# GpSimd makes both parts of LoRA weights and divides attention weights; three attention steps inside the query products

## The diff under test

- LoRA weights: GpSimd makes both the high and the low part; ScalarE made the high part before. ScalarE squares the context during the first eight mixes; TensorE sums the squares after the hidden products. The copy `GPART` comes after mix 12, and the two sigmoids earlier; the sigmoid's table is loaded at mix 1.
- Group norm: the root and the reciprocal come before the first weight split; two scalings instead of three come before the first low part.
- Attention: the exponentials are divided on GpSimd before the transpose; the spread of reciprocals, the copy `OR` and the product `TO` are gone; ScalarE writes the high part of the outputs from PSUM and VectorE the low part. Sink terms and reciprocals are made for one step instead of two. There are four score buffers instead of three, and transposes come three steps behind the scores instead of two.
- Steps 0 to 2 are put between the last query products (after blocks 5, 6 and 7 of the second half).

The diff, cut to its core:

```diff
         FOLD_ORDER = (0, 1, 3, 2)
+        AHEAD = 3
...
             for n in range(CB):
                 plain_part(n)
-            act.wait_ge(in_c, 16 * 10)
+                if n == 1:
+                    act.activation(small[:, 94:95], small[:, 0:1], ACT.Sigmoid).then_inc(al.sem, al.step())
+                if 2 <= n < 6:
+                    if n == 2:
+                        act.wait_ge(in_ctx, 16)
+                    for kb in (2 * n - 4, 2 * n - 3):
+                        act.activation(CSQ[kb][:], CXF[:, kb, :], ACT.Square).then_inc(al.sem, al.step(("csq", kb)))
             for n in range(CB, 2 * CB):
                 plain_part(n)
-                if n % 2 == 0:
-                    weight_hi(("w", "a", "ga", "gb")[(n - CB) // 2])
-                if n == 8:
-                    act.wait_ge(in_ctx, 16)
-                if n < 12:
-                    for kb in (2 * n - 16, 2 * n - 15):
-                        act.activation(CSQ[kb][:], CXF[:, kb, :], ACT.Square).then_inc(al.sem, al.step(("csq", kb)))
-            act.wait_ge(pl.sem, pl.at(("hid", "g")))
-            act.activation(GPART[:], PB[1][:], ACT.Copy).then_inc(al.sem, al.step("gpart"))
+                if n == 12:
+                    act.activation(GPART[:], PB[1][:], ACT.Copy).then_inc(al.sem, al.step("gpart"))
+            act.activation(hidg0[:], PB[0][:], ACT.Sigmoid).then_inc(al.sem, al.step("hidg0"))
             for n in range(2 * CB, 3 * CB):
                 plain_part(n)
-                if n == 2 * CB + 4:
-                    act.activation(hidg0[:], PB[0][:], ACT.Sigmoid).then_inc(al.sem, al.step("hidg0"))
+                if n == 2 * CB + 2:
                     act.wait_ge(pl.sem, pl.at("gsum"))
                     act.activation(hidg1[:], PB[1][:], ACT.Sigmoid).then_inc(al.sem, al.step("hidg"))
+                if n == 2 * CB + 4:
                     hidden_hi("ga", "hidg0")
                     hidden_hi("gb", "hidg")
 
...
             dg, pg = STEP["dve_gn"], STEP["pe_gn"]
-            split_hi(UWO)
             act.wait_ge(pg.sem, pg.at("var"))
             act.activation(KNI[:, EARLY:T], PB[7][:, EARLY:T], ACT.Sqrt, scale=1.0 / HD, bias=small[:, 1:2]).then_inc(ag.sem, ag.step("root"))
+            split_hi(UWO)
             split_hi(UWO + 1)
...
-            query_squares(1)
-            query_root(1)
             NT = 32
-            SPLIT_AT = {1: UBO + 3, 16: UBO + 4, 24: UBO + 5, 32: UBO + 6}
-            for i in range(NT + 4):
-                if 2 <= i < NT + 2:
-                    k = i - 2
+            SPLIT_AT = {4: UBO + 3, 16: UBO + 4, 24: UBO + 5, 32: UBO + 6}
+
+            def attention_step(i):
+
+                if 3 <= i < NT + 3:
+                    k = i - 3
                     act.wait_ge(pa.sem, pa.at(("tr", k)))
                     if k >= 3:
                         act.wait_ge(pa.sem, pa.at(("pv", k - 3)))
                     act.activation(PTR[k % 3][:], PB[6][:], ACT.Copy).then_inc(aat.sem, aat.step(("ptr", k)))
-                if i >= 5 and i % 2 == 1:
-                    p = (i - 5) // 2
-                    act.wait_ge(pa.sem, pa.at(("bc", p)))
-                    if p >= 2:
-                        act.wait_ge(da.sem, da.at(("to", p - 2)))
-                    act.activation(OR[p % 2][:], PB[7][:, 0:256], ACT.Copy).then_inc(aat.sem, aat.step(("o", p)))
+                if i >= 6 and i % 2 == 0:
+                    p = (i - 6) // 2
+                    act.wait_ge(pa.sem, pa.at(("pv", 2 * p + 1)))
+                    act.activation(hidh[:, p // 2, pair_half(p)], PB[7][:, pair_half(p)], ACT.Copy).then_inc(aat.sem, aat.step(("hi", p)))
                 if i < NT:
                     st = stats(i // 2)
                     for par in range(2):
                         c = 2 * (i % 2) + par
                         act.wait_ge(da.sem, da.at(("nm", i, par)))
-                        pb = S1[i % 3][:, par * 256:(par + 1) * 256]
+                        pb = S1[i % 4][:, par * 256:(par + 1) * 256]
                         act.activation(pb, pb, ACT.Exp, scale=-1.0, bias=st[:, c:c + 1], accum_out=st[:, 4 + c:5 + c]).then_inc(aat.sem, aat.step(*([("e", i)] if par else [])))
-                    if i % 2 == 1:
-                        act.wait_ge(da.sem, da.at(("sink", i // 2)))
-                        act.activation(st[:, 8:12], st[:, 8:12], ACT.Exp).then_inc(aat.sem, aat.step(("exp", i // 2)))
+                    c = 2 * (i % 2)
+                    act.wait_ge(da.sem, da.at(("sink", i)))
+                    act.activation(st[:, 8 + c:10 + c], st[:, 8 + c:10 + c], ACT.Exp).then_inc(aat.sem, aat.step(("exp", i)))
                 if i in SPLIT_AT:
                     split_hi(SPLIT_AT[i])
+
+            for i in range(AHEAD):
+                attention_step(i)
+            query_squares(1)
+            attention_step(AHEAD)
+            query_root(1)
+            for i in range(AHEAD + 1, NT + 5):
+                attention_step(i)
             act.activation(small[:, 94:95], small[:, 0:1], ACT.Sqrt).then_inc(aat.sem, aat.step())
             split_hi(UBO + 7)
...
             pg, ag = STEP["pe_gn"], STEP["act_gn"]
-            split_lo(UWO)
             dve.wait_ge(ag.sem, ag.at("root"))
             dve.reciprocal(KNI[:, EARLY:T], KNI[:, EARLY:T]).then_inc(dg.sem, dg.step("gni"))
+            split_lo(UWO)
             split_lo(UWO + 1)
...
-            for cb in range(1, 4):
-                scaled(cb)
+            scaled(1)
+            scaled(2)
             gn_lo(0)
-            for cb in range(4, CB):
+            for cb in range(3, CB):
                 scaled(cb)
...
-            queries(1)
...
-            SPLIT_AT = {2: UBO + 2, 3: UBO + 3, 17: UBO + 4, 25: UBO + 5, 33: UBO + 6}
-            for i in range(NT + 5):
+            SPLIT_AT = {4: UBO + 2, 5: UBO + 3, 17: UBO + 4, 25: UBO + 5, 33: UBO + 6}
...
+
                 if i < NT:
...
-                        dve.tensor_tensor_reduce(S1[i % 3][:, par * 256:(par + 1) * 256], PB[4 + par][:, 0:256], BAND[:, 1 if n else 0, :],
+                        if i >= 4:
+                            dve.wait_ge(pa.sem, pa.at(("tr", i - 4)))
+                        dve.tensor_tensor_reduce(S1[i % 4][:, par * 256:(par + 1) * 256], PB[4 + par][:, 0:256], BAND[:, 1 if n else 0, :],
...
-                    if i % 2 == 1:
-                        dve.wait_ge(da.sem, da.at(("nm", i, 1)))
-                        both = vec[:, COLS["sinks"] + 2 * cb:COLS["sinks"] + 2 * cb + 2].unsqueeze(1).to_broadcast([P, 2, 2])
-                        dve.tensor_tensor(st[:, 8:12].rearrange("p (a b) -> p a b", a=2), st[:, 0:4].rearrange("p (a b) -> p a b", a=2), both, ALU.add).then_inc(da.sem, da.step(("sink", p)))
-                if i == 1:
+                    c = 2 * (i % 2)
+                    dve.wait_ge(da.sem, da.at(("nm", i, 1)))
+                    dve.tensor_tensor(st[:, 8 + c:10 + c], st[:, c:c + 2], vec[:, COLS["sinks"] + 2 * cb:COLS["sinks"] + 2 * cb + 2], ALU.add).then_inc(da.sem, da.step(("sink", i)))
+                if i == AHEAD + 1:
                     query_scales(1)
-                if 5 <= i <= 8:
-                    query_normed(i - 1)
-                if i % 2 == 0 and 2 <= i < NT + 2:
-                    p = (i - 2) // 2
-                    st = stats(p)
-                    dve.wait_ge(aat.sem, aat.at(("exp", p)))
-                    dve.tensor_tensor(st[:, 12:16], st[:, 4:8], st[:, 8:12], ALU.add).then_inc(da.sem, da.step(("den", p)))
...
-                if i % 2 == 1 and i >= 5:
-                    p = (i - 5) // 2
-                    dve.wait_ge(aat.sem, aat.at(("o", p)))
-                    if p >= 2:
-                        dve.wait_ge(da.sem, da.at(("ol", p - 2)))
-                    dve.tensor_tensor(TO[p % 2][:], OR[p % 2][:], PB[7][:, 256:512], ALU.mult).then_inc(da.sem, da.step(("to", p)))
+                if AHEAD + 4 <= i <= AHEAD + 7:
+                    query_normed(i - AHEAD)
+                if 1 <= i < NT + 1:
+                    k = i - 1
+                    st, c = stats(k // 2), 2 * (k % 2)
+                    dve.wait_ge(aat.sem, aat.at(("exp", k)))
+                    dve.tensor_tensor(st[:, 12 + c:14 + c], st[:, 4 + c:6 + c], st[:, 8 + c:10 + c], ALU.add).then_inc(da.sem, da.step(("den", k)))
+                    dve.wait_ge(da.sem, da.at(("den", k)))
+                    dve.reciprocal(st[:, 12 + c:14 + c], st[:, 12 + c:14 + c]).then_inc(da.sem, da.step(("rden", k)))
                 if i % 2 == 0 and i >= 6:
                     p = (i - 6) // 2
-                    cs = slice(p % 2 * 256, p % 2 * 256 + 256)
-                    dve.wait_ge(da.sem, da.at(("to", p)))
-                    dve.tensor_copy(hidh[:, p // 2, cs], TO[p % 2][:]).then_inc(da.sem, da.step(("oh", p)))
-                    dve.wait_ge(da.sem, da.at(("oh", p)))
-                    dve.tensor_tensor(hidl[:, p // 2, cs], TO[p % 2][:], hidh[:, p // 2, cs].bitcast(F32), ALU.subtract).then_inc(da.sem, da.step(("ol", p)))
```

(142 more changed lines are left out.)

4 lines of the change are left out of this document (removed).

## What the kernel has to compute

```python
def rwkv7_time_mix(h, v_first, vres, mu, w_rkv, w0, w1, w2, a0, a1, a2, g1, g2, k_k, k_a, r_k, gn_g, gn_b, wo):
    xs = h[None] + xx[None] * mu[:, None, None, :]
    xv, xw, xa, xg = xs[2], xs[3], xs[4], xs[5]
    w_log = -jax.nn.softplus(-(w0 + jnp.tanh(xw @ w1) @ w2).astype(f32)) - 0.5
    a = jax.nn.sigmoid(a0 + (xa @ a1) @ a2)
    g = jax.nn.sigmoid(xg @ g1) @ g2
    mean = jnp.mean(y, axis=-1, keepdims=True)
    var = jnp.mean(jnp.square(y - mean), axis=-1, keepdims=True)
    y = (y - mean) * lax.rsqrt(var + GN_EPS) * gn_g.reshape(H, N).astype(f32) + gn_b.reshape(H, N).astype(f32)
...
def swa_sink_attention(q, k, v, sinks):
    '''Causal sliding-window GQA (window WINDOW) in banded blocks with ALiBi and per-head sinks.
    q (B,T,Hq,D) normalised and scaled; k,v (B,T,Hkv,D). Returns (B,T,Hq*D).'''
    B, T, _, D = q.shape
    nb = T // BLOCK
    qb = q.reshape(B, nb, BLOCK, N_KV_HEADS, GROUP, D)
    kb = k.reshape(B, nb, BLOCK, N_KV_HEADS, D)
    vb = v.reshape(B, nb, BLOCK, N_KV_HEADS, D)
    pad = ((0, 0), (1, 0), (0, 0), (0, 0), (0, 0))
    kcat = jnp.concatenate([jnp.pad(kb, pad)[:, :-1], kb], axis=2)
    vcat = jnp.concatenate([jnp.pad(vb, pad)[:, :-1], vb], axis=2)
    s = jnp.einsum('bnqhgd,bnshd->bnhgqs', qb, kcat, preferred_element_type=jnp.float32)
    qi = jnp.arange(BLOCK)[:, None]
    kj = jnp.arange(2 * BLOCK)[None, :]
    dist = qi + BLOCK - kj
    blk = jnp.arange(nb)[:, None, None]
    valid = (dist >= 0)[None] & (dist < WINDOW)[None] & ((blk > 0) | (kj >= BLOCK)[None])
    slopes = jnp.exp2(-8.0 * jnp.arange(1, N_Q_HEADS + 1, dtype=jnp.float32) / N_Q_HEADS)
    alibi = slopes.reshape(N_KV_HEADS, GROUP)[:, :, None, None] * dist.astype(jnp.float32)
    s = jnp.where(valid[None, :, None, None], s - alibi, -jnp.inf)
    sink = sinks.astype(jnp.float32).reshape(N_KV_HEADS, GROUP)[None, None, :, :, None, None]
    m = jnp.maximum(jnp.max(s, axis=-1, keepdims=True), sink)
    p = jnp.exp(s - m)
    p = p / (jnp.sum(p, axis=-1, keepdims=True) + jnp.exp(sink - m))
    o = jnp.einsum('bnhgqs,bnshd->bnqhgd', p.astype(v.dtype), vcat)
    return o.reshape(B, T, N_Q_HEADS * D)
```

## Where the time went without the edit

| what | us |
|---|---|
| device time, median of 3 runs | 2058.68 (2058.35 to 2059.91) |
| device time of the profiled execution | 2060.57 |
| its span | 2058.7 |
| TensorE busy | 1995.5 (97%) |
| VectorE busy | 1171.2 (57%) |
| ScalarE busy | 782.4 (38%) |
| GpSimd busy | 169.8 (8%) |

### One profiled run, no edit

The page is one execution under the profiler, slowest core; times in us unless marked ns, Lnnn a source line. Parts: engine busy times, 40 slices in busy tenths (PEclk is TensorE's granted clock), DMA queues, the critical chain, the costliest instruction groups (busy, mean ns, idle before and its releaser), DMA issues.

```text
span 2058.7 us, 35192 instructions
## 1 busy us (share of the span) xinstructions
PE 1995.5 (97%) x14372; PEld 1604.6 (78%) x14372; DVE 1171.2 (57%) x1781; ACT 782.4 (38%) x1367; POOL 169.8 (8%) x130
## 2 busy tenths in 40 slices
PE   6999999989999999998999999999999999999997
PEld 2677799977787878775777887877886788888885
DVE  5689766566544344467565747485564255656423
ACT  6777333334322122337632222234343134444311
POOL 1000222200202021000002012020000010000001
PEclk9999999999999999999999999999999989999999
DMA  5321000032233323230144544534530122232431
GB/s 191 115 90 45 2 4 4 22 128 92 93 102 94 101 92 92 86 101 22 49 176 160 178 145 152 184 145 140 173 117 21 54 87 95 88 106 92 143 92 41
DMA packets 61003, 201.47 MB, mean 98 GB/s; under 512 B 8000, under 2 KB 11200, under 8 KB 59584
## 3 DMA queue, kind: packets, MB, share of 16 engines
q1 hardware_dynamic: 60096, 192.93, 28.5%
q10 hardware_dynamic: 768, 6.55, 1.0%
HBM read 190.68 MB, written 6.42 MB: 96 GB/s over the span
## 4 chain that ended last, share of the span: by engine, by line
PE 71%; issue 17%; DVE 7%; ACT 2%; POOL 2%; DMA 0%; DVEq 0%; POOLq 0%; SPq 0%; ACTq 0%
PE bank L1975 17%; PE bank L1977 17%; PE bank L1976 17%; POOL HS L2749 2%; PE bank L2189 2%; PE bank L2204 1%; PE bank L2157 1%; PE bank L2161 1%; DVE wlo L1215 1%; DVE HR L1575 1%; PE bank L2455 1%; PE bank L2441 1%; DVE GBZ L1392 1%; PE bank L2476 1%; PE bank L2586 1%
## 5 line engine op out<-in xcount | busy, mean ns | idle before, releaser
L1215 DVE TENSOR_TENSOR wlo<-raw,whi 128x1024 fp32r<-128x1024 f32 x270 | 327.7, 1223 | 574.1 <-ACT whi L682 572.0
L682 ACT ACTIVATE whi<-raw 128x1024 fp32r<-128x1024 f32 x270 | 282.2, 1056 | 710.6 <-PE bank L1977 686.8
L1975 PE MATMUL bank<-inh,whi 128*128 128x512 f32 x1200 | 470.5, 392 | 1.9 <-DVE inl L1452 1.6
L1977 PE MATMUL bank<-inh,wlo 128*128 128x512 f32 x1200 | 467.0, 389 | 0.0
L1976 PE MATMUL bank<-inl,whi 128*128 128x512 f32 x1200 | 467.0, 389 | 0.0
L1975 PEld LDWEIGHTS bank<-inh,whi 128*128 128x128 f32 x1200 | 225.2, 188 | 58.4 <-issue 6.5
L1977 PEld LDWEIGHTS bank<-inh,wlo 128*128 128x128 f32 x1200 | 225.2, 188 | 47.1
L1976 PEld LDWEIGHTS bank<-inl,whi 128*128 128x128 f32 x1200 | 225.3, 188 | 46.9 <-issue 1.0
L1975 PE MATMUL bank<-hidh,whi 128*128 128x512 f32 x576 | 228.5, 397 | 8.2 <-DVE HR L1575 5.5
L1977 PE MATMUL bank<-hidh,wlo 128*128 128x512 f32 x576 | 224.5, 390 | 0.0
L1976 PE MATMUL bank<-hidl,whi 128*128 128x512 f32 x576 | 224.3, 389 | 0.0
(11 more groups left out here) (415 smaller groups left out, 2853.4 us busy)
## 6 DMA issues: line engine op xcount, KB each, us to landing
raw<-in_mlp_w SPq DMA_DIRECT2D x128, 512.0 KB, 3.6
ADW<-in_w_ada SPq DMA_DIRECT2D x32, 768.0 KB, 5.0
raw<-in_w_up SPq DMA_DIRECT2D x44, 512.0 KB, 3.6
raw<-in_w_in SPq DMA_DIRECT2D x28, 512.0 KB, 3.7
raw<-in_a_w_rkv SPq DMA_DIRECT2D x24, 512.0 KB, 3.5
raw<-in_w_down SPq DMA_DIRECT2D x22, 512.0 KB, 3.5
raw<-in_a_wo SPq DMA_DIRECT2D x8, 512.0 KB, 8.1
raw<-in_b_wq SPq DMA_DIRECT2D x8, 512.0 KB, 3.4
```

The lines of the kernel that those rows point to most:

```text
L682: act.activation(whi[u % SLOTS][:, :], raw[u % SLOTS][:, :], ACT.Copy).then_inc(w_hi, 1)
L1215: dve.tensor_tensor(lo[:, :], r[:, :], h[:, :].bitcast(F32), ALU.subtract).then_inc(w_lo, 1)
L1975: pe.matmul(o, w[:, wc], xh, start=start, stop=False)
L1977: return pe.matmul(o, r[:, wc], xh, start=False, stop=stop)
```

## Measured

Change in run time: -0.23%.

The changed kernel takes 2054.39 us (median of 11 executions, 2053.03 to 2056.43) against 2059.3 us (2058.35 to 2060.62). The ratio is 0.9977, 95% interval 0.9968 to 0.9986: 4.9 us or 0.23% faster, where 18 us were forecast. The profiled execution of the changed kernel took 2053.37 us (that of before 2060.57 us), so the two traces differ by 7.1 us of span, somewhat more than the medians.

A forecast was written before the change was run, and what follows sets the result against it. TensorE, 97% busy, was taken to set the time nearly everywhere, so only its waits or removed instructions could pay: 2058.7 - 7 (opening) - 7 (attention steps) - 3 (start of attention) - 0.5 (group norm) = about 2041 us, range 2032 to 2051.

The forecast's parts named there:

- Start of attention: First exponentials: three steps inside the query products overlap part of TensorE's 2.42 us wait and VectorE's 3.35 us reciprocal; 3 us gained.
- Attention steps: Attention step pairs: dropping the spread of reciprocals saves TensorE 0.54 us per pair, 8.6 us; 7 us taken after some waits.
- Opening: LoRA weight splits: copies, squares and table load leave the chain TensorE waits on (4.30 and 3.42 us), GPART earlier; 7 us gained.
- the check of GpSimd: Opening: GpSimd's eight passes of 1024 columns, about 22 us, fit if started near 22 us, since LoRA outputs begin at 57 us.
- Group norm: Group norm: reordered splits gain about 0.5 us.
- The way to the other side: Attention: GpSimd's multiplication takes 2 us or more beside VectorE, 32 steps wait 0.6 us each; near 2060 us; slower given 0.03.

## Looking back

### Why the prediction was wrong

The forecast was 2041 us (2032 to 2051), 18 us faster, as a sum of four terms. The measured time is 2054.4 us, 4.9 us faster. The direction was right, the size was not. **The main cause is the start of attention: the three attention steps inside the query products cost 2.6 us there instead of giving 3 us, mostly because the root and the reciprocal of the second half of the query norms then come late and hold up steps already under way.** With the steps put back behind the products, and the rest kept, the kernel took 2049.3 us, 5.1 us less. That is still 8 us above the forecast. Most of these are the attention steps, whose saving counted in their steady part alone (3.8 us short), and the opening, in which GpSimd slows VectorE (2.7 us short).

- *Start of attention, forecast 3 us gained.* This step failed, and with the wrong sign. From the first query norms to step 10 it took 39.62 us against 37.00 before; with the steps put back, 35.68 us. The forecast had named both harmful facts (two table loads around the second root, the 3.35 us reciprocal) and counted them too low. In the old order the root came 4.0 us behind the last query product, and the reciprocal ran beside the load of the exponential's table, for which TensorE stood anyway (2.42 us). In the new order the root stands behind a step's exponentials, 11.3 us behind the last query product, and the reciprocal then blocks VectorE while TensorE's next scores wait for it: 7.1 us between the scores of steps 5 and 6, where 2.4 us is usual. With the root alone moved ahead of step 3, 2.5 us came back in the trace (37.08 us). That kernel took 2049.5 us, but about 2.3 us of its gain lie in a later stretch that was not changed and had a higher clock. TensorE's clock stayed at the lower level for 13.7 us in the changed kernel, instead of 6.8 us; it fell at 928.8 us, after TensorE had stood idle for 2.80 us, and again at 935.6 us, after 1.39 us. What the clock alone cost was not separated.

- *Attention steps, forecast 7 us gained by dropping the spread of reciprocals.* The mechanism and the rate were right: a pair of steps went from 5.19 us (the forecast read 5.1) to 4.75 us, and 16 x 0.44 us would be the 7 us. What failed is to count all 16 pairs at that rate. In the steady part, from step 10 to step 31, it gave 4.5 us. The tail after step 31 then took 35.23 us instead of 33.89 us. A likely reason is that the division on GpSimd and one more step of lag make the chain from the last scores to the last outputs longer, with nothing at the end to cover it; no run took one of the two away. With the steps put back, all of attention was 4.5 us shorter than before; that is what dropping 16 x 0.54 = 8.6 us of TensorE work was worth.

- *Opening, forecast 7 us gained.* 4.3 us came in the trace, and 4.0 to 4.9 us in the traces of the four kernels that have this opening. The opening's changes alone took 2053.95 us against 2059.06 us, 5.1 us less (3.1 to 7.0 by the interval). What failed is the check of GpSimd. It asked if GpSimd would be done in time (22 us of work; in fact 17 us, from 25.4 to 42.0, where a start near 22 was assumed), not what it does to VectorE meanwhile. VectorE's mixes with two SBUF inputs took up to 2.84 us instead of 0.75 us, each until a GpSimd instruction had ended. The 24 mixes together took 27.3 us, against 23.7 us before, when GpSimd made only the low parts. With GpSimd's subtractions left out they took 19.6 us and the LoRA outputs began 7.1 us earlier, 1.15 us of it because the first mix came earlier. So taking 4 x 1.04 us from ScalarE cost VectorE 3.6 us.

- *Group norm, forecast 0.5 us.* From the last sums to the first product of the output weights it took 8.44 us, before 9.34 us: 0.9 us. But the second block of these products then waited 0.6 us longer for VectorE, so 0.3 us stayed.

- *The way to the other side* (GpSimd's multiplication at 2 us or more, each step waiting for it) did not happen: it took 1.04 us in the median and 1.94 us at most, the latter beside a weight split of VectorE. The term was set by a slower instruction, one that reads two full tensors (1.37 us for 512 columns).

The terms measured in the traces: 4.3 for the opening, 0.3 for the group norm, 0.5 for attention (-2.6 at its start, 4.5 in the middle, -1.3 in the tail; 4.5 in all with the steps put back). That is about 5 us together, against 4.9 us between the medians. The agreement is closer than the data allow: executions of one kernel differ by about 3 us, the recurrence, which nobody changed, took 382.0 to 384.2 us in six traces, and one stretch behind the diff varies by 2.4 us with the clock.

### What to carry to other kernels

Before a stage is pulled ahead, look what was running in the gap it fills: a root, a table load and a long reciprocal that were hidden at a standstill become blocks in a running pipeline, and TensorE's clock may fall as well. Before work is given to GpSimd, look for VectorE instructions with two SBUF inputs in the same stretch; ask what GpSimd does to them, not only when it is done. Work taken from the full engine in a pipeline of steps pays in the steady part alone: count the fill and the drain apart. Before a few us between two kernels are put down to a change, line up the two traces beyond it: here a stretch with the same instructions took 34.97 or 32.61 us, depending on the granted clock (0.76 or 0.84).

### What the hardware showed

- VectorE and GpSimd alternated strictly, one instruction each, as long as both had work: six GpSimd instructions (1.38 to 2.68 us) and six mixes from 29.5 to 42.6 us. The wait stands in the trace as duration and not as idle time, so VectorE appears 100% busy.
- It goes both ways: GpSimd's division takes 1.04 us alone and 1.94 us when it starts during a 1.2 us weight split of VectorE (two SBUF inputs). Beside VectorE's bias and maximum, whose scores come from PSUM, it stays at 1.04 us.
- On GpSimd, 1024 columns of float32 took 1.04 us to round (one input) where no mix was running at its start, and 1.26 to 1.39 us where one was; to subtract (two inputs) it took 2.37 us in the kernel before with no mix running at its start, and up to 2.69 us in the changed kernel. The Trainium skill, "GPSIMD Engine Reference", section "Engine selection", calls one-input work roughly line-rate and two-input work about twice as slow as on VectorE. For two inputs the trace agrees (VectorE's own subtraction of 1024 columns takes 1.22 us); for one input no VectorE instruction of that shape stands beside it here.
